# A mixture-of-experts stage: another order of single and paired experts, and paired outputs added by one-hot products

### What does this kernel compute?

```python
def _moe_ffn(x2d, ...):                 # top 4 of 32 experts for each token
    top_val, top_idx = lax.top_k(x2d @ router_w + router_b, 4)
    gate = softmax(top_val)
    ...
    def expert_block(x, e):
        hg, hl = split(x @ w_gu[e] + b_gu[e], 2)
        hg = minimum(hg, 7); hl = clip(hl, -7, 7)
        return ((hl + 1) * hg * sigmoid(1.702 * hg)) @ w_down[e] + b_down[e]
    y[token] += gate * expert_block(...)

h = DEEPNORM_ALPHA * x + ffn
h = h + sigmoid(h @ ple_gate_w) * (p @ ple_proj)
x = layer_norm(h, ln2_g, ln2_b)
```

### What does the change do?

The order becomes five singles, a pair, and then five times three singles and a pair: `sssss p sss p sss p sss p sss p sss p`. `Unit` works out its numbers from its place in that string. The first six units and the last four are written out, and a hardware loop runs the four rounds between.

A pair's output no longer goes through HBM. ACT writes its rounded high part to `y_parts` (the memory of `y`) at m = 2 and 3 of the unit behind, DVE the low part beside it at m = 3 and 4. DVE makes a one-hot matrix `back_sel` of the pair's token indices (128 slots x 512 tokens) at the pair's end. PE then multiplies, for each of eight 128-column blocks k, high and low part by `back_sel` into one of two `pd` banks (`join`, behind chunks 3 to 6, two blocks each), and DVE adds the banks to `x` (`take_joined`, behind its subtractions for chunks 7 to 10). The two scatters of a pair go. At the end, the last pair's eight joins alternate with the eight turns of the `y` rows, and the embedded tiles come behind them; `vector_p` and `vector_proj` (the low parts of `p` and `ple_proj`) stand behind DVE's last addition. The warm-up matmuls between turns go.

```diff
+ORDER = "sssssp" + 5 * "sssp"
+ROUND_FROM, ROUNDS, ROUND_UNITS, ROUND_WIDE, ROUND_PAIRS = 6, 4, 4, 3, 1
...
+    run(range(ROUND_FROM))
+    with eng.Fori(0, ROUNDS) as i:
+        run(range(ROUND_FROM, ROUND_FROM + ROUND_UNITS), i)
+    run(range(ROUND_FROM + ROUNDS * ROUND_UNITS, UNITS))
...
             def _(sp):
                 all_units(sp, unit)
                 sp.wait_ge(spilled, 16)
                 sp.wait_ge(saved, 16)
-                sp.wait_ge(w_low, (WIDE - 1) * CHUNKS + 7)
+                sp.wait_ge(scattered, WIDE * 16)
+                sp.wait_ge(used, (UNITS - 1) * CHUNKS + 6)
+                ple.sync_y(sp)
+                sp.wait_ge(used, (UNITS - 1) * CHUNKS + 9)
                 ple.sync_proj(sp)
...
             def _(pool):
-                def scatter_right(n):
-                    pool.wait_ge(scattered, (n.at + n.pairs - 1) * 16)
-                    pool.sem_inc(issued, 1)
-                    scatter_rows(back_right[:, :], 1 - n.odd)
...
-                    else:
+                    elif not n.behind:
                         scatter(n)
...
-                        pool.wait_ge(scattered, (n.at + n.pairs) * 16)
+                        if n.behind:
+                            pool.wait_ge(joined, n.pairs * DT)
+                        else:
+                            pool.wait_ge(scattered, (n.wide + n.pair) * 16)
                         pool.sem_inc(returned, 1)
...
             def _(pe):
                 def ready(n, m, g, kh):
                     if m >= 8:
                         pe.wait_ge(t_low, n.at * 2 + (kh + 1))
-                        if kh == 0 and not n.first:
+                        if kh == 0 and n.behind:
+                            pe.wait_ge(joined_taken, n.pairs * DT + (g - 1))
+                        elif kh == 0 and not n.first:
                             pe.wait_ge(y_ready, n.at * 2 + (g - 1))
+                def join(pairs, odd, k):
+
+                    if k == 0:
+                        pe.wait_ge(back_placed, pairs)
+                        pe.wait_ge(y_low, pairs * 2)
+                    if k >= 2:
+                        pe.wait_ge(joined_taken, (pairs - 1) * DT + (k - 1))
+                    c = slice(k * P, (k + 1) * P)
+                    nc.tensor.matmul(pd[:, k % 2, :], y_parts[:, odd, c], back_sel, start=True, stop=False)
+                    nc.tensor.matmul(pd[:, k % 2, :], y_parts[:, 1 - odd, c], back_sel, start=False, stop=True).then_inc(joined, 1)
...
+                    if n.behind and kk == 3 and 3 <= m < 7:
+                        join(n.pairs, 1 - n.odd, 2 * m - 6)
+                        join(n.pairs, 1 - n.odd, 2 * m - 5)
...
                 all_units(pe, unit)
-                rest.tensor(pe, y_ready)
+                for k in range(DT):
+                    ple.tensor_turn(pe, k)
+                    join(PAIRS, (UNITS - 1) % 2, k)
+                rest.tensor(pe)
                 ple.tensor(pe)
...
             def _(dve):
+                def place_back(n):
+
+                    nc.vector.tensor_copy(back_row[:, 0:1], back[:, n.odd:n.odd + 1]).then_inc(back_rows, 1)
+                    dve.wait_ge(back_rows, n.pairs * 2 + 1)
+                    nc.vector.tensor_scalar(back_row[:, 1:1 + NT], tile_starts[:, :], back_row[:, 0:1], None, ALU.add).then_inc(back_rows, 1)
+                    dve.wait_ge(turned, n.at * 2 + 2)
+                    dve.wait_ge(back_rows, n.pairs * 2 + 2)
+                    nc.vector.tensor_tensor(back_sel.rearrange("p (j s) -> p j s", j=NT), K.c("iota").unsqueeze(1).to_broadcast([P, NT, P]),
+                                            back_row[:, 1:1 + NT].unsqueeze(2).to_broadcast([P, NT, P]), ALU.is_equal).then_inc(back_placed, 1)
+
+                def weighted_low(at, odd, d, singles):
+                    c = slice(d * 512, (d + 1) * 512)
+                    if d == 0:
+                        dve.wait_ge(scattered, singles * 16)
+                    dve.wait_ge(y_ready, at * 2 + (d + 1))
+                    nc.vector.scalar_tensor_tensor(y_parts[:, 1 - odd, c], pd[:, d, :], gneg[:, odd:odd + 1], y_parts.bitcast(F32)[:, odd, c],
+                                                   ALU.mult, ALU.subtract).then_inc(y_low, 1)
+
+                def take_joined(pairs, k):
+                    dve.wait_ge(joined, (pairs - 1) * DT + (k + 1))
+                    nc.vector.tensor_tensor(x[:, k, :], x[:, k, :], pd[:, k % 2, :], ALU.add).then_inc(joined_taken, 1)
...
                         if not n.pair and (not n.first or m >= 2):
                             low_part(n, m)
+                        if n.behind and m in (3, 4):
+                            weighted_low(n.at - 1, 1 - n.odd, m - 3, n.wide)
+                        if n.behind and m in (7, 8, 9, 10):
+                            take_joined(n.pairs, 2 * m - 14)
+                            take_joined(n.pairs, 2 * m - 13)
...
                 all_units(dve, unit)
-                turned_low(WIDE - 1, 1)
+                for d in (0, 1):
+                    weighted_low(UNITS - 1, (UNITS - 1) % 2, d, WIDE)
+                for k in range(DT + 1):
+                    if k < DT:
+                        ple.vector_turned(dve, k)
+                    if k:
+                        dve.wait_ge(ple.added, k)
+                        take_joined(PAIRS, k - 1)
                 ple.vector_p(dve)
                 ple.vector_proj(dve)
...
     class Embedding, tensor:
         for t in range(DT):
             embedded_tile(t)
-        for k in range(DT):
-            turn(k)
         for n in range(DT):
             tile(n)
```

More of the change, by code:

```diff
@@ new lines, in __init__ @@
+    def __init__(self, place, i=0):
+        before = ORDER[:place]
+        singles, self.pair = before.count("s"), ORDER[place] == "p"
+        self.first, self.last = place == 0, place == UNITS - 1
+        self.behind = not self.first and ORDER[place - 1] == "p"
+        self.odd, self.off, self.turn = place % 2, place * CHUNKS, i * (16 * ROUND_UNITS * CHUNKS // RAW)
+        self.at = i * ROUND_UNITS + place
+        self.wide = i * ROUND_WIDE + (singles - self.pair)
+        self.pairs = i * ROUND_PAIRS + before.count("p")
+        self.rank = EXPERTS - 1 if self.first else i * (2 * ROUND_PAIRS) + 2 * before.count("p") if self.pair else i * ROUND_WIDE + (FEW + singles - 1)
+        self.bias = i * (64 * ROUND_WIDE + 128 * ROUND_PAIRS) + (64 * (singles + (not self.pair)) + 128 * (before.count("p") + self.pair))
@@ L2334, in mixture, with run @@
+def all_units(eng, unit):
+    def run(places, i=0):
+        for place in places:
+            unit(Unit(place, i), Unit(place + 1, i) if place + 1 < UNITS else None)
+    run(range(ROUND_FROM))
+    with eng.Fori(0, ROUNDS) as i:
+        run(range(ROUND_FROM, ROUND_FROM + ROUND_UNITS), i)
+    run(range(ROUND_FROM + ROUNDS * ROUND_UNITS, UNITS))
 def mixture(K, a, x, place_y, gates, kept, saved, gain, shift):
@@ L2361, in mixture @@
         vc = K.sb(ctx, "vc", [P, 512])
+        with ExitStack() as high:
+            y_parts = K.sb(high, "y_parts", [P, 2, D], F32R)
         y = K.sb(ctx, "y", [P, 2, D])
@@ L2373, in mixture @@
             sg = K.sb(held, "sg", [P, 512])
+            with ExitStack() as high:
+                hb_parts = K.sb(high, "hb_parts", [P, 2, 512], F32R)
             hb = K.sb(held, "hb", [P, 2, 512])
@@ L2775, in unit @@
                                 x_part(n, 1)
-                            if m in (2, 3):
-                                weighted(n.at - 1, 1 - n.odd, m - 2)
+                            if m in ((0, 1) if n.pair else (2, 3)):
+                                weighted(n.at - 1, 1 - n.odd, m % 2, n.behind)
                         if m in (5, 9):
@@ L2897, in unit @@
                             if m == 8 and n.pair:
-                                pay(following.at, 1 - n.odd, following.pair)
+                                pay(following.at, 1 - n.odd)
                         if m in (5, 9):
@@ L2904, in unit @@
                             turned_low(n.wide, 0)
-                    if not n.last and not n.pair:
-                        pay(following.at, 1 - n.odd, following.pair)
+                    if n.pair:
+                        place_back(n)
+                    elif not n.last:
+                        pay(following.at, 1 - n.odd)
                 step = Own(dve, step_done)
-                start = Unit(0, 0, EXPERTS - 1, 64, 0, 0, 0, 0, first=True)
+                start = Unit(0)
                 step(nc.vector.tensor_scalar(routed0, gates[:, :, :], 0.0, None, ALU.is_gt))
```

130 lines of the change are left out of this document (46 added, 84 removed).

### What did one profiled run look like?

How to read it: one execution, slowest core, us unless ns; L and a number is a source line. 1 busy time by engine, 2 the same in 40 slices (tenths; PEclk the granted TensorE clock), 3 DMA queues, 4 the chain that set the end, 5 groups by cost and what they waited for, 6 DMA issues and landing times. The chain is left out here.

```text
span 3281.2 us, 48141 instructions
## 1 busy us (share of the span) xinstructions
PE 3121.0 (95%) x18751; PEld 2346.5 (72%) x18751; DVE 2092.6 (64%) x2561; ACT 1598.0 (49%) x1943; POOL 211.7 (6%) x202
## 2 busy tenths in 40 slices
PE   8998899999989999999999999999999999999998
PEld 6876567574747474848768777788877776778886
DVE  6745758484848484849478866666438876566544
ACT  4424336464646473737376355444226536444422
POOL 0000001121212121211000000000000000000000
PEclk9999999999999999999999999999999999999999
DMA  4113259999999999998122111222322211123331
GB/s 152 59 33 104 79 198 373 412 399 410 390 407 387 409 388 403 392 406 322 63 87 72 66 46 40 89 97 97 108 73 78 72 65 37 54 87 99 96 106 62
DMA packets 117708, 600.37 MB, mean 183 GB/s; under 512 B 19490, under 2 KB 23090, under 8 KB 67138
## 3 DMA queue, kind: packets, MB, share of 16 engines
q1 hardware_dynamic: 105442, 580.57, 46.6%
q0 software_dynamic: 12096, 17.40, 2.1%
HBM read 582.62 MB, written 27.33 MB: 186 GB/s over the span
## 5 line engine op out<-in xcount | busy, mean ns | idle before, releaser
L2823 DVE TENSOR_TENSOR wl<-raw,wh 128x2048 fp32r<-128x2048 f32 x174 | 397.1, 2288 | 69.8 <-ACT wh L2736 68.9
L2736 ACT ACTIVATE wh<-raw 128x2048 fp32r<-128x2048 f32 x174 | 333.5, 1917 | 134.3 <-PE pu L2634 62.4
L4740 ACT ACTIVATE w_high<-w_raw 128x1024 fp32r<-128x1024 f32 (+1 forms) x112 | 129.0, 1152 | 302.0 <-PE acc L4712 161.1
L2632 PE MATMUL pu<-wh,Xh 128*128 128x512 f32 x640 | 259.8, 406 | 16.2 <-DVE wl L2823 16.2
L4789 DVE TENSOR_TENSOR w_low<-w_raw,w_high 128x1024 fp32r<-128x1024 f32 (+1 forms) x112 | 150.0, 1339 | 180.4 <-PE ps L4670 95.1
L2633 PE MATMUL pu<-wl,Xh 128*128 128x512 f32 x640 | 253.1, 395 | 0.0
L2634 PE MATMUL pu<-wh,Xl 128*128 128x512 f32 x640 | 253.0, 395 | 0.0
L4692 PE MATMUL ps<-x_high,w_high 128*128 128x512 f32 x640 | 249.1, 389 | 0.0
L4693 PE MATMUL ps<-x_low,w_high 128*128 128x512 f32 x640 | 249.0, 389 | 0.0
L3537 PE MATMUL acc<-x_high,w_high 128*128 128x512 f32 x528 | 219.7, 416 | 1.5 <-ACT hq L3946 1.5
L3538 PE MATMUL acc<-x_low,w_high 128*128 128x512 f32 x528 | 207.5, 393 | 1.7 <-issue 1.7
(11 more groups left out here) (920 smaller groups left out, 7208.9 us busy)
## 6 DMA issues: line engine op xcount, KB each, us to landing
raw<-in_exp_w SPq DMA_DIRECT2D x234, 1024.0 KB, 16.1
y<-in_exp_w SPq DMA_DIRECT2D x78, 1024.0 KB
more_raw<-in_exp_w SPq DMA_DIRECT2D x72, 1024.0 KB, 17.4
w_raw<-in_w_in SPq DMA_DIRECT2D x100, 512.0 KB, 3.4
w_raw<-in_w_up SPq DMA_DIRECT2D x80, 512.0 KB, 3.7
w_raw<-in_w_down SPq DMA_DIRECT2D x32, 704.0 KB, 4.0
w_raw<-in_w_out SPq DMA_DIRECT2D x32, 384.0 KB, 3.1
kv_raw<-in_w_mem_kv SPq DMA_DIRECT2D x16, 512.0 KB, 3.8
```

Of the source, the lines that this page charges most:

```text
L2632: nc.tensor.matmul(o, lh[:, k, :], wh[:, m % PARTS, c], start=(m >= 8 and kh == 0 and kk == 0), stop=False)
L2736: nc.scalar.activation(wh[:, m % PARTS, :], piece, ACT.Copy).then_inc(w_high, 1)
L2823: nc.vector.tensor_tensor(wl[:, m % PARTS, :], slot_of(n, m)[0], wh[:, m % PARTS, :], ALU.subtract).then_inc(w_low, 1)
```

### How long did it take before?

| | us |
|---|---|
| median of three runs | 3282.59 |
| span of the profiled execution, first to last instruction | 3281.2 |
| mixture, first unit to the last expert's last product | 500.4 to 1557.6 |
| PE busy, of the span | 3121.0 (95%) |
| DVE busy | 2092.6 (64%) |
| ACT busy | 1598.0 (49%) |
| read from HBM | 582.62 MB |

### Did it help?

Slower: a run takes 0.9% more time than it did.

The changed kernel takes 3312.57 us (median of 4 runs, 3311.92 to 3314.05), the kernel before 3282.36 on the same chip: 1.009 times as long, interval 1.0076 to 1.0104. The forecast was 3303, the range 3268 to 3328. It is slower, as forecast, by 30 us and not by 20.

The account below looks back on a forecast made before the run. PE, with DVE close behind, paces singles and the weight stream paces pairs. Mixture +14.5 and end +6.0 make +20.5 on the span of 3281.2, 3301.7, plus 1.4 to the runs' median: 3303 us; range 3268 to 3328.

Parts of the forecast that it names:

- rival (d): Both stops in each of five units behind pairs are followed by slow matmuls: 13.5 us more, 3317; chance 0.11.
- the single behind a pair: Unit carrying the joins: 40.5 + 3.6 products + 4.0 and 1.2 stops + 0.7 clock = 50.0 us; bounds 44.1 to 52.7.
- The first stop: At join 2, behind chunk 4: PE waits 4.0 us for join 0's addition, queued behind chunk 7's subtraction on DVE.
- the term for the clock: Single behind a pair: 0.7 us added for slow matmuls after a stop; chunk 0 had shown 1.7.
- the second stop: At joins 6 and 7: chunk 9's high part waits for chunk 5's use; 1.2 us more PE wait.
- Pairs: All six pairs take 46.67 us, like the first before, as longer singles drain the backlog; bounds 44.5 to 51.42.
- rival (b): Backlog stays: pairs after the first still take 51.42 us, 23.8 more, 3327; chance 0.11.
- rival (c): First wait halves and the queue gets as shallow as in the opening: 23 us less, 3280; chance 0.16.
- Rival (a): Stream bounds everything, additions hide: single behind a pair 44.1 us, pairs as the first, 3274, faster; chance 0.24.
- The scatters: A pair's two removed scatters: 1.9 us of stream a period, counting only where the stream bounds; POOL issue 0.
- Unrolled code: 14 unit bodies written out instead of 6: 0 to 8 x 2.1 us, taken as 0.
- The end: From last expert matmul to first gate tile's end: 36.3 us against 30.3, +6.0; bounds +3 and +9.

Follow-up runs that it names:

- filled stop: Changed kernel with five unread products of 512 columns and one of 256 on PE ahead of the first five pairs' third join: 3304.2 us, ratio 1.0069.
- reordered end: Changed kernel with p's and v's low parts after the fifth last join's additions, embedded tiles between and behind the last joins: 3318.9 us, ratio 1.0109.
- order alone: Changed kernel with the first five pairs scattered in two halves as before, only the last pair joined: 3279.0 us, ratio 0.9983.
- no joins: Changed kernel without its first five pairs' products, low parts, additions and waits, their outputs missing: 3281.7 us, ratio 0.9988.
- products alone: Changed kernel keeping joins' products and low parts, without the first five pairs' eight additions each and the waits for them: 3280.8 us, ratio 0.9998.
- additions earlier: Changed kernel with each pair of the loop's additions one chunk earlier in DVE's order, nothing left out: 3286.6 us, ratio 1.0010.
- first and fourth run: Changed kernel without its first five pairs' joins, 3281.7 us; changed kernel with those pairs scattered as before, 3279.0 us.
- four filling products: Changed kernel with four unread products of 512 columns on PE ahead of the first five pairs' third join: 3305.8 us, ratio 1.0065.

### Why the prediction came out as it did

The forecast had the sign and the mechanism (a stop of PE made by DVE's order) right, and was 9.6 us short: 3312.6 lies just above its own range (3290 to 3312) and nearer to rival (d)'s 3317 than to 3303. The mixture grew by 22.3 (1079.5 against 1057.2), not by 14.5. The parts of the miss: the single behind a pair, 5 x 1.46 = 7.3; the mixture's start, 1.0; six pairs, 0.8; the time outside the span, 2.2 instead of 1.4 (runs vary by more). The rest comes to -0.4.

**The single behind a pair: 50.0 forecast, 51.46 measured.** The second such unit of each kernel in its three stretches, the forecast's parts worked out from its rows; the filled stop and the reordered end (the first run of that experiment) differ from the changed kernel only in what lies in the stop, or after the loop:

| us | forecast | after | filled stop (five and a half products) | end reordered |
|---|---|---|---|---|
| unit's start to third join | 24.0 | 24.09 | 24.42 | 24.10 |
| third to fifth join (with chunk 5) | 4.8 | 5.84 | 4.33 | 6.74 |
| fifth join to unit's end | 21.2 | 21.62 | 21.66 | 21.64 |

The first stop was right to 0.1, the second nearly (1.29 for 1.2, and two joins at 0.6 instead of 0.45 behind it). The failed step is the term for the clock, 0.7 at the third join: the low clock cost 1.5 there (5.84 against 4.33; 1.4 as the mean of the five units). With the reordered end it cost 1.6 to 2.7, 2.4 in the unit shown, where chunk 0 had run fast and the stop was 5.5 long and not 3.9; that is why that kernel's loop was longer with the same code in it. The earlier trace rows had priced it at 1.7, and the sum took 0.7 without a reason; that a wait may hide it is said, in rival (d), of the second stop alone. Nothing hid it behind the first: with the stop filled, the stretch behind the fifth join was as long as ever (21.66), so what the clock had cost came off the unit, less 0.3 that the filling products took themselves. Rival (d) asked 1.7 for both stops; it was nearly right for the first, and behind the second it was about 0.3.

**Pairs: 46.67 forecast, 46.8 measured.** Their main reason held: the longer single drained the backlog, and neither rival (b), with its 51.42, nor the 44.5 of rival (c) came. The 1.9 us of scatters, which the forecast counted with it, showed no effect. But the step took the two lengths as separate terms, and they are one. Averages per period, in the profiled executions:

| kernel | single behind | pairs | period |
|---|---|---|---|
| order alone | 40.5 | 51.1 | 163.6 |
| no joins | 40.3 | 51.6 | 163.8 |
| products alone | 43.6 | 48.5 | 164.1 |
| additions earlier | 46.1 | 47.0 | 165.0 |
| filled stop (five and a half products) | 50.4 | 46.6 | 169.0 |
| after | 51.5 | 46.8 | 170.3 |

Up to about 46 us a longer single is nearly paid back by the pair, and the stream sets 163.6 to 165 us; beyond, the pair has reached its floor and every microsecond counts. Rival (a) had a wrong price: it kept 46.67 for the pair beside a single of 44.1 and came to 3274, where the products alone, at 43.6, took 3280.8. Its 46 us was where such a sum breaks even with the kernel before; that the paying back ends at about the same length is chance. A period loads five experts, 62.9 MB, so 164 us are 384 GB/s of weights; with all other transfers, the period of the order alone shown above moved 402. At the about 425 GB/s that the prediction cites (the Trainium skill, HBM Reference, Specifications (TRN2)), the weights of a period would take 148 us, an estimate from that page's figure. Single windows here come near it (417 GB/s with the order alone), a whole period does not.

**The scatters: 0 in the sum, 0 found,** by the first and fourth run. **Unrolled code: 0,** found 0. **The order:** one single fewer behind a pair and one cheap pair; the order alone ran its mixture 11 us faster than before (1046.1 against 1057.2), of which the stretch behind it took back 7.4 (1730.9 against 1723.5).

**The end: +6.0 forecast, +4.9 measured** at the forecast's own mark: the first gate tile ends 35.1 us after the end of the last product (36.3 forecast), where it was 30.2. The y rows were there sooner, so the first addition ran 1.9 us after the last product and not 3.9, and the low parts were done at 15.7 and not 17.4. Another 1.0 came behind the gate tiles, from a cause that I did not find; the whole stretch behind the mixture grew by 5.9 (1729.4 against 1723.5), and in other kernels with the same end it lies between 1727.5 and 1731.8, so that the sum's 6.0 fits so well is partly luck. The reading of its slack was wrong: I took the low parts at the end of DVE's order for the binding link, and when they were moved, PE stood elsewhere, at the branch.

**The start.** The first unit starts at 501.44 and not at 500.44. The order alone, with the same additions to the start-up code, has 500.43, so they need not cost this; but the profiles of the other versions start between 501.1 and 503.5, and there is one profile of the kernel before, so whether it is variation of the stages ahead stays open.

### What carries over to other kernels?

An operation added to an engine in arrears is priced by its place in that engine's queue and by who waits behind it: the same products and additions cost 31 us at one place and 5 one chunk earlier (3312.6 and 3286.6, against 3281.7 without them). Where a stream sets a period, don't add up units: ask up to what length one unit's growth is paid back by the next, and where that ends. Of the versions here that compute the whole result, the order alone with the scatters kept is the fastest, 0.9983 of the kernel before (0.9974 to 0.9993) and 1% below the changed one; adding the pairs by products gained nothing over it.

### What did the runs show of the chip that was not expected?

- Behind the same 2.7 us wait at a unit's start, chunk 0 took 4.46 us in the changed kernel and 2.9 in the kernel with four filling products, and the third join came 24.1 after the unit's start in both, because DVE sets it. The Trainium skill (TensorE: Matmul & The Clock Gate, HAM oscillation — how this bites in real kernels) describes a loop that waits for data between its groups of matmuls and starts slow after every wait. Here the 3.9 us stop was followed by slow matmuls each time, the 2.7 us one in some units only (five of six in the kernel before), and one of 2.1 us in all five units with four filling products, but not in the first unit with the earlier additions.
- In this kernel a low clock cost only where PE was the next to be waited for: some 1.6 us at chunk 0 (4.46 against 2.9) vanished in the following stop, 1.5 behind that stop counted in full.
- Some 3.5 us between two instructions of PE, with two kinds of instruction packets and no semaphore, appeared when a branch lost its cover; that the branch made them is argued and not shown.
